# A decoder step on one core: the first norm inside the adaLN stage, norms of two tiles in turn, tile 0's expert slots split 68/24/24

## The chip, the cores and the metric

The kernel runs on one core of one Trainium2 chip. TensorE (PE, with its weight loads PEld), VectorE (DVE), ScalarE (ACT), GpSimd (POOL) and SyncE (SP) run their own instruction streams and meet at semaphores; 16 DMA engines move data between HBM and SBUF. SP, ACT and POOL issue transfers. The metric is the device time of one execution in microseconds, median over runs. All arithmetic is fp32.

## What is computed

One layer of a decoder for 512 prompt tokens and 8 sample tokens, width 2048. The reference, cut to what matters:

```python
def decoder_layer(x, c, wl, bufs):
    sh1, sc1, gt1, sh2, sc2, gt2 = ada_mod(c, w_ada, b_ada)     # silu(c) @ w_ada + b_ada, six vectors
    h = rms_norm(x, norm_g[0]) * (1 + sc1) + sh1
    mix, kv_rows, gv = token_mixers(h, w_in, ...)                # h @ w_in, three attention groups, a gated MLP
    x = x + gt1 * rms_norm(mix @ w_out, norm_g[1])
    h = rms_norm(x, norm_g[2]) * (1 + sc2) + sh2
    x = x + gt2 * rms_norm(peer(h, w_q, sub_keys, expert_u, expert_v), norm_g[3])
    return x, kv_rows, gv
```

`peer` scores every token against product keys, picks 8 x 16 = 128 experts per token, and sums `gate * gelu(h . expert_u[e]) * expert_v[e]` over them. Each expert is one 2048-wide row of `expert_u` and one of `expert_v`.

## The kernel before

Tokens are five tiles: four prompt tiles of 128 rows and one of the 8 samples. The work runs in stages, each closed by a barrier over all engines, and stages hand tensors on through HBM scratch (`mods_d`, `proj_d`, `mix_d`, `x1_d`, `h2_d`, `scores_d`):

1. **ada** (0 to 101 us): `silu(c)` is turned, then `silu(c) @ w_ada` is made for the first 4 of 12 chunks of `w_ada` (1024 columns each; two make one of the six vectors SH1, SC1, GT1, SH2, SC2, GT2, in that order). A chunk is loaded in four parts of 2 MB on SP's queue into two buffers (`Modulation.load`), multiplied (`multiply`), biased and scaled by the norm's gain on DVE (`fold`), and stored to `mods_d` (`store`).
2. **proj1** (to 388): tile 0 and the samples. SP loads x, the vectors SC1 and SH1 (prompt rows broadcast to 128 partitions, `load_mods`), the first two of 22 `w_in` chunks of 256 columns, then four `w_ada` parts. Norm per tile: ACT Square and Sqrt, DVE reciprocal, scale, shift, PE turns, ACT copies to `hT`. Then per chunk c: the product (`TurnedProduct`: weights stationary, result turned back), and one part of 6 further `w_ada` chunks (24 parts, the last three after the last product). On SP each chunk's `w_in` load (c + 2), then the `w_ada` part (c + 4), then the store of the result.
3. **mix1** (to 510): attention and gated MLP of those tiles.
4. **out1** (to 638): `mix @ w_out` in 8 chunks, then the residual norm: vectors GT1, SC2 and SH2 are loaded over the weight buffer `w` once the last product has read it; per tile, one after the other: Square and root of y, gate and add x (`x1`), Square and root of x1, scale and shift (`h2`), PE turn, ACT copy to `hT`.
5. **route1** (to 754): `h @ w_q` and the key scores, with the last 2 chunks of `w_ada`.
6. **front2** (to 1529): tiles 1 to 3: norm, 44 steps of 128 columns of `w_in` (a chunk of 256 is loaded for every two steps; the load of chunk c is issued when step 2c - 3 is done), from step 20 on attention units between the matmuls (one a step from step 20 to 35, two from 38 on, six after the last step). In between, tile 0's expert slots: one slot is a gather of 128 rows of `expert_u` and one of `expert_v` (1 MB each) issued by POOL into a ring of four buffers, a DVE dot product (`Slots.dot`), gelu and gate on ACT (`weigh`), and a DVE add (`add`). 84 of tile 0's 128 slots run here, two in each of the first 42 steps.
7. **out2** (to 1783): as out1 for three tiles, without turned product: 24 products (8 chunks x 3 tiles) into three PSUM banks, ACT copies each to y. 16 slots in four rounds: ACT does two `weigh` in every three copies, ahead of the copy.
8. **route2** (to 1984): 16 products and 16 slots, one `weigh` ahead of each copy.
9. **expert** (to 4070): the remaining 12 slots of tile 0, 128 slots each of tiles 1 to 3, the samples' slots, and the last norm. It is the same code before and after.

What each engine runs is an order written out by hand; an engine waits at each instruction for the semaphores named there, and whatever stands behind waits too. In out2, `chunk_pair` on ACT is `weigh`, wait for the product, copy; DVE's `sum_round` is dot 0, then for j = 0 to 3: dot j + 1, add j; POOL's `gather_round` issues both gathers of buffer j once the slot in it has been added. PE's product of tile t in chunk c waits for the copy of the same bank in chunk c - 1.

## Time and profile before

| | us |
|---|---|
| median of 3 runs | 4076.63 (4066.76 to 4080.12) |
| profiled execution | 4072.08 |
| its span | 4070.0 |
| granted TensorE clock, share of full speed | 0.914 |
| PE busy, share of span | 3043.4, 75% |
| DVE | 2128.9, 52% |
| POOL | 1276.8, 31% |
| ACT | 872.8, 21% |
| HBM read and written | 1434.4 MB and 39.9 MB |

The profile is of one execution. Engine shares over the whole span mix stages with different limits, so the useful views are those cut by stage: the windows view gives the busy time of each engine, the granted clock, the DMA engines' busy share and the rate in a stretch; the timeline gives each instruction with its start, its length and, in brackets, how long its engine stood idle before it and what ended that; the DMA view gives the median time from issue to landing.

### The profile page before, as it was taken

What the parts mean: (1) busy time and instruction counts of PE and PEld (TensorE: products, weight loads), DVE (VectorE), ACT (ScalarE), POOL (GpSimd) and SP (SyncE); (2) the same over time, 40 slices, a digit from 0 to 9 for tenths busy, and PEclk for the clock granted to TensorE, in tenths of its full rate; (3) what the DMA queues carried; (4) which work ended last, traced back from release to release, by engine and by line L of the source; (5) the groups of instructions that cost most, each with busy time, mean ns of one, the idle gap of its engine ahead of it and who ended that gap; (6) DMA issues with size and microseconds to landing.
All of it is one profiled execution on the core that took longest, in us unless ns stands there. A gap on an engine that the chain in (4) does not pass through costs nothing.

```text
span 4070.0 us, 34839 instructions
## 1 busy us (share of the span) xinstructions
PE 3043.4 (75%) x11618; PEld 1662.3 (41%) x11618; DVE 2128.9 (52%) x3278; ACT 872.8 (21%) x2174; POOL 1276.8 (31%) x1126
## 2 busy tenths in 40 slices
PE   4696466558799898849787777777777777777775
PEld 1675365434455467735432232232332333222221
DVE  1111611377697653344355655556667665555553
ACT  0100111211144351120122222222222222222212
POOL 0001000144366312203344443333444443343432
PEclk8798587778899899969999999999999999999998
DMA  8998568699999877858699999999999999999997
GB/s 335 371 400 317 176 220 284 228 412 340 381 363 380 337 246 283 300 190 305 266 422 421 422 422 421 422 421 421 422 422 422 422 421 422 421 422 422 422 421 315
DMA packets 406883, 1471.07 MB, mean 361 GB/s; under 512 B 43397, under 2 KB 231149, under 8 KB 265957
## 3 DMA queue, kind: packets, MB, share of 16 engines
q0 software_dynamic: 152784, 1098.41, 65.6%
q1 hardware_dynamic: 229138, 357.85, 24.8%
q10 hardware_dynamic: 24844, 13.33, 1.1%
q8 instruction: 65, 1.06, 0.1%
q14 instruction: 52, 0.43, 0.0%
HBM read 1434.43 MB, written 39.86 MB: 362 GB/s over the span
## 4 chain that ended last, share of the span: by engine, by line
issue 24%; POOL 13%; DMA 12%; DVE 1%; ACT 0%; POOLq 0%; PE 0%; SPq 0%; DVEq 0%; ACTq 0%; PEldq 0%
DMA slots_u<-in_expert_u_dram,experts 11%; POOL slots_u L2087 6%; POOL exp_v_more L2088 4%; POOL slots_v L2088 3%; DMA slots_u<-in_expert_u_dram,exp_experts_s 1%; DVE slots_u L535 0%; DMA exp_gain_s<-mods_d 0%; DVE exp_y L2109 0%; POOLq L2083 0%; DVE exp_y L2110 0%; PE exp_acc L2285 0%; ACT exp_acc L2187 0%; ACT exp_y L2186 0%; ACT L2189 0%; DVE exp_onehot L1832 0%
## 5 line engine op out<-in xcount | busy, mean ns | idle before, releaser
L2237 PE MATMUL exp_acc<-slots_v,exp_diag 128*128 128x512 f32 x1600 | 757.0, 618 | 260.7 <-ACT exp_diag L2177 251.0
L2237 PE MATMUL exp_acc<-exp_v_more,exp_diag 128*128 128x512 f32 x1568 | 743.7, 624 | 221.9 <-ACT exp_diag L2177 218.7
L535 DVE CUSTOM_DVE_ANT_0 slots_u<-slots_u,exp_h_odd 128x2048 f32<-128x2048 f32 x256 | 586.7, 2292 | 537.3 <-DMA slots_u<-in_expert_u_dram,experts 534.7
L2087 POOL DMA_INDIRECT slots_u<-in_expert_u_dram,experts x392 | 383.0, 977 | 1059.3 <-DVE slots_dots L535 970.3
L535 DVE CUSTOM_DVE_ANT_0 slots_u<-slots_u,slots_h 128x2048 f32<-128x2048 f32 x256 | 585.0, 2290 | 245.8 <-DMA slots_u<-in_expert_u_dram,experts 213.6
L2237 PEld LDWEIGHTS exp_acc<-slots_v,exp_diag 128*128 128x128 f32 x1600 | 296.2, 194 | 721.3 <-ACT exp_diag L2177 409.2
L1588 PE MATMUL front_low<-front_hT,front_w 128*128 128x384 f32 x1408 | 499.9, 505 | 115.6 <-DMA front_w<-in_w_in_dram 111.3
L2237 PEld LDWEIGHTS exp_acc<-exp_v_more,exp_diag 128*128 128x128 f32 x1568 | 296.0, 197 | 668.2 <-issue 451.2
L541 ACT ACTIVATE slots_gelu<-slots_dots 128x1 f32<-128x1 f32 x520 | 105.5, 203 | 1632.3 <-DVE slots_dots L535 1620.4
L522 POOL DMA_INDIRECT slots_u<-in_expert_u_dram,experts x120 | 242.5, 2020 | 670.6 <-DVE slots_sum L555 637.1
L555 DVE SCALAR_TENSOR_TENSOR slots_sum<-slots_v,slots_weight,slots_sum 128x2048 f32<-128x2048 f32 x116 | 272.0, 2345 | 241.8 <-ACT slots_weight L548 241.8
L1588 PEld LDWEIGHTS front_low<-front_hT,front_w 128*128 128x128 f32 x1408 | 266.3, 196 | 289.1 <-DMA front_w<-in_w_in_dram 116.8
L2088 POOL DMA_INDIRECT slots_v<-in_expert_v_dram,experts x196 | 234.9, 1198 | 60.2 <-issue 60.2
L1969 PE MATMUL route_acc<-hT,route_w 128*128 128x136 f32 (+1 forms) x1024 | 232.6, 390 | 24.3 <-DMA route_w<-in_w_q_dram 24.3
L2088 POOL DMA_INDIRECT exp_v_more<-in_expert_v_dram,experts x196 | 187.2, 955 | 61.9 <-issue 61.9
L1969 PEld LDWEIGHTS route_acc<-hT,route_w 128*128 128x128 f32 x1024 | 161.2, 195 | 97.7 <-DMA route_w<-in_w_q_dram 28.1
L322 PE MATMUL proj_product_acc<-proj_hT,proj_w 128*128 128x136 f32 x1408 | 174.9, 283 | 14.9 <-DMA proj_w<-in_w_in_dram 14.3
L322 PEld LDWEIGHTS proj_product_acc<-proj_hT,proj_w 128*128 128x128 f32 x1408 | 168.5, 192 | 25.7 <-DMA proj_w<-in_w_in_dram 22.8
L523 POOL DMA_INDIRECT slots_v<-in_expert_v_dram,experts x120 | 166.6, 1388 | 36.8 <-issue 36.8
L1766 PE MATMUL out_acc<-out_w,hT 128*128 128x256 f32 x768 | 168.6, 383 | 5.4 <-DMA out_w<-in_w_out_dram 5.4
L2177 ACT ACTIVATE exp_diag<-ident,slots_weight 128x128 f32<-128x128 f32 x396 | 158.9, 401 | 12.9
L1766 PEld LDWEIGHTS out_acc<-out_w,hT 128*128 128x128 f32 x768 | 147.7, 192 | 26.1 <-issue 5.6
(357 smaller groups left out, 2362.1 us busy)
## 6 DMA issues: line engine op xcount, KB each, us to landing
proj_ada_w<-in_w_ada_dram SPq DMA_DIRECT2D x24, 2048.0 KB, 16.6
proj_w<-in_w_in_dram SPq DMA_DIRECT2D x22, 2048.0 KB, 13.5
front_w<-in_w_in_dram SPq DMA_DIRECT2D x22, 2048.0 KB, 27.9
ada_ada_w<-in_w_ada_dram SPq DMA_DIRECT2D x16, 2048.0 KB, 24.1
out_w<-in_w_out_dram SPq DMA_DIRECT2D x16, 2048.0 KB, 8.5
route_w<-in_w_q_dram SPq DMA_DIRECT2D x16, 2048.0 KB
route_ada_w<-in_w_ada_dram SPq DMA_DIRECT2D x8, 2048.0 KB, 19.3
slots_u<-in_expert_u_dram,experts POOLq DMA_INDIRECT x512, 17.3
```

The source lines that it names most:

```text
L322: last = self.nc.tensor.matmul(self.acc[b][:, 0:self.W], self.w[:, j, k, b * P:(b + 1) * P], self.hT[:, k, :], start=(k == 0), stop=(k == ...
L522: pool.indirect_dma_start(self.u[:, j], None, self.U, at).then_inc(self.u_in[j], 16)
L523: pool.indirect_dma_start(self.v[:, j], None, self.V, at).then_inc(self.v_in[j], 16)
L535: self.nc.vector.tensor_tensor_reduce(u, u, h2, 1.0, 0.0, ALU.mult, ALU.add, self.dots[:, e:e + 1])\
L555: self.nc.vector.scalar_tensor_tensor(self.sum[:], self.v[:, j], self.weight[:, j:j + 1], self.sum[:], ALU.mult, ALU.add).then_inc(self.v_ ...
L1588: last = nc.tensor.matmul(acc[s % 2][:, 0:W], w[:, c % 2, k, s % 2 * P:(s % 2 + 1) * P], hT[:, k], start=(k == 0), stop=(k == KD - 1))
L1766: last = nc.tensor.matmul(acc[t][0:n, 0:CK], hT[:, k, c:c + n], w[:, j, k, :], start=(k == 0), stop=(k == KD - 1))
L1969: last = nc.tensor.matmul(acc[b][:, 0:W], w[:, j, k, b * P:(b + 1) * P], hT[:, k, :], start=(k == 0), stop=(k == KD - 1))
L2087: pool.indirect_dma_start(slots.u[:, j], None, slots.U, at).then_inc(slots.u_in[j], 16)
L2088: pool.indirect_dma_start(v_of(k % VR), None, slots.V, at).then_inc(v_in[k % VR], 16)
L2177: nc.scalar.activation(diag[:, e], ident[:], ACT.Copy, scale=slots.weight[:, j:j + 1])\
L2237: last = nc.tensor.matmul(acc[:, c * N:(c + 1) * N], lhsT, rows[:, c * N:(c + 1) * N], **flags)
```

## The change

- `w_ada`'s 12 chunks are split 4/4/2/2 over ada, proj1, out1 and route1 (before 4/6/2 over ada, proj1, route1). proj1 has one part in each of its first 16 chunks, out1 one in each of its 8; out1 makes SC2.
- Square, root, scaling by the root and turning of x for tile 0 and the samples stand in the ada stage, ahead of the `w_ada` products on PE; x is loaded ahead of `w_ada` on SP, x_sample on ACT's queue. The vectors SC1 and SH1 are turned on PE at the stage's end, copied to SBUF, and applied to the turned x on DVE: prompt rows by one `tensor_scalar` with two per-partition operands for each of 16 blocks, samples by two `tensor_tensor`. `hT` and `w` live across both stages; the first two `w_in` chunks are loaded by SP at the end of ada's queue. proj1 begins with its products.
- out1 and out2: GT1 and SC2 have buffers of their own. x and GT1 are loaded during the products, SC2 too in out2; in out1 SC2 is loaded after its store. SH2 is loaded after the last product as before. The norms run in the order of `steps`, part 0 (gate) and part 1 (scale) of different tiles in turn.
- Tile 0's slots before the expert stage are 68 + 24 + 24 in place of 84 + 16 + 16. In front2 they are spread over all 44 steps; out2 has one `weigh` ahead of every copy, route2 three to every two copies. The loops concerned are written out instead of looped.

```diff
-ADA_FIRST, ADA_SECOND = 2 * Modulation.PER, 3 * Modulation.PER
-ADA_THIRD = Modulation.CHUNKS - ADA_FIRST - ADA_SECOND
+ADA_FIRST, ADA_SECOND, ADA_THIRD, ADA_FOURTH = 4, 4, 2, 2
...
 def modulation_stage(...)
         @block.sync
+            sp.dma_start(x[:], x_prompt[0, 0:P]).then_inc(x_in, 16)
             for i in range(ada.count):
                 for q in range(ada.PARTS):
                     ada.load(sp, i, q)
+            for j in range(2):
+                sp.dma_start(w[:, j], w_in[0].rearrange("(k p) n -> p k n", p=P)[:, :, j * CK:(j + 1) * CK])\
+                  .then_inc(w_ready[j], 16)
...
         @block.scalar
+            for t, (rows, n, col) in enumerate(tiles):
+                if t:
+                    act.wait_ge(turned, 1)
+                    act.dma_start(rows, x_sample.rearrange("b s d -> (b s) d")).then_inc(x_in, 16)
...
+                nc.scalar.activation(low[0:n].rearrange("p a k -> p (a k)"), rows, ACT.Square,
+                                     accum_out=stat[0:n, 0, t:t + 1]).then_inc(squared, 1)
...
+                nc.scalar.activation(stat[0:n, 1, t:t + 1], stat[0:n, 0, t:t + 1], ACT.Sqrt, bias=eps[0:n],
+                                     scale=1.0 / D).then_inc(rooted, 1)
+            for t, (rows, n, col) in enumerate(tiles):
+                for q in range(4):
+                    act.wait_ge(x_turned, 4 * t + q + 1)
+                    nc.scalar.copy(hT[:, 4 * q:4 * q + 4, col:col + n], psX[:, (4 * t + q) % 3, :, 0:n])\
+                        .then_inc(psX_free, 1)
             ada.store(act)
+            act.wait_ge(m_turned, 1)
+            nc.scalar.copy(modsT[:].rearrange("p i g b r -> p g i (b r)"), mods_turned).then_inc(m_set, 1)
             ada.wait_stored(act)
...
         @block.tensor
+            for t, (rows, n, col) in enumerate(tiles):
+                pe.wait_ge(scaled, t + 1)
+                turn(nc, pe, rows, n, psX, ident, psX_free, x_turned, 4 * t)
             pe.wait_ge(condT_ready, 1)
+            pe.wait_ge(squared, 2)
             for i in range(ada.count):
                 for q in range(ada.PARTS):
                     ada.multiply(pe, i, q)
+            pe.wait_ge(ada.folded, ada.count)
+            for i in range(ada.count):
+                for g in range(ada.SIDE):
+                    rows = ada.rows(g)
+                    for b in range(2):
+                        last = nc.tensor.transpose(mods_turned[:, g, i, b * ROWS:(b + 1) * ROWS],
+                                                   ada.mods[rows, i, b * P:(b + 1) * P], ident[rows, rows])
...
         @block.vector
+                nc.vector.tensor_scalar(rows, rows, stat[0:n, 2, t:t + 1], None, ALU.mult).then_inc(scaled, 1)
             for i in range(ada.count):
                 ada.fold(dve, i)
+            dve.wait_ge(m_set, 1)
+            dve.wait_ge(psX_free, 8)
...
+            nc.vector.tensor_tensor(of_samples, of_samples, of_all(SC1)[:, :, 0:NS], ALU.mult).then_inc(applied, 1)
+            for k in range(KD):
+                nc.vector.tensor_scalar(hT[:, k, 0:P], hT[:, k, 0:P], block_of(SC1, k)[:, NS:ROWS], block_of(SH1, k)[:, NS:ROWS],
+                                        ALU.mult, ALU.add)
...
 def projection_stage(...)
-        parts_at = lambda c: range(c, c + 1) if c < CHUNKS - 1 else range(c, PARTS)
+        parts_at = lambda c: range(c, min(c + 1, PARTS))
...
-            load(0)
-            load(1)
             for n in range(ada.PARTS):
                 ada.load(sp, 0, n)
...
-FRONT_SLOTS = 84
+FRONT_SLOTS = 68
+OUT_ROUNDS, ROUTE_ROUNDS = 6, 6
...
-    PER, BUSY = 2, FRONT_SLOTS // 2
+    slots_at = lambda s: range(FRONT_SLOTS * s // STEPS, FRONT_SLOTS * (s + 1) // STEPS) if s < STEPS else ()
...
 def output_stage(...)
-        vec = {GT1: [quarter(0, 0)], SC2: [quarter(0, 1)], SH2: [quarter(1, 0)]}
+        vec = {GT1: [m.sb("vec_gate", [P, D])[:]], SC2: [m.sb("vec_scale", [P, D])[:]], SH2: [quarter(1, 0)]}
...
+        steps = [(0, 0), (0, 1), (1, 0), (0, 2), (1, 1), (1, 2)] if NTL == 3 else [(0, 0), (0, 1), (1, 0), (1, 1)]
...
+            for c in range(CHUNKS):
...
+                sp.dma_start(w[:, c % 2], w_view[:, :, c * CK:(c + 1) * CK]).then_inc(w_ready[c % 2], 16)
+                if ada:
+                    ada.load(sp, c // ada.PARTS, c % ada.PARTS)
+                if c == 2:
+                    load_x()
+                if c == 4:
+                    load_mods(sp, mods_d, GT1, vec[GT1], mod_in[GT1])
+                if c == 5 and not ada:
+                    load_mods(sp, mods_d, SC2, vec[SC2], mod_in[SC2])
...
-            for s in (GT1, SC2, SH2):
-                load_mods(sp, mods_d, s, vec[s], mod_in)
+            load_mods(sp, mods_d, SH2, vec[SH2], mod_in[SH2])
+            if ada:
+                ada.wait_stored(sp)
+                load_mods(sp, mods_d, SC2, vec[SC2], mod_in[SC2])
...
                     for t, (at, n, _) in enumerate(tiles):
-                        if slots and t < R // 2:
-                            slots.weigh(act, base + i, R // 2 * j + t)
+                        k = NTL * (2 * i + j) + t
+                        slots.weigh(act, base + k // R, k % R)
                         act.wait_ge(acc_full[j], NTL * i + t + 1)
...
 def routing_stage(...)
-                        if slots:
-                            slots.weigh(act, base + i, R // 2 * j + b)
+                        for k in range(3 * (2 * i + j) + b, 3 * (2 * i + j) + 2 * b + 1) if slots else ():
+                            slots.weigh(act, base + k // R, k % R)
                         act.wait_ge(acc_full[b], 2 * i + j + 1)
```

## Rows read from the trace of the kernel before

**Rows 1.** Windows view: stretch, engines' busy us (instructions), granted clock, DMA share, GB/s.
```profile
12.00:90.00 78.00, 43.16 (x480) 14.84 (x480) 6.70 (x16) 0.00 (x0) 0.00 (x0) 0.82 1.01 399
138.00:378.00 240.00, 224.71 (x2264) 192.82 (x2263) 34.10 (x120) 14.01 (x56) 0.00 (x0) 0.99 1.01 382
522.00:590.00 68.00, 65.41 (x543) 63.64 (x543) 6.81 (x29) 4.36 (x16) 0.00 (x0) 0.98 0.68 221
590.00:638.00 48.00, 5.83 (x34) 5.05 (x32) 19.95 (x16) 13.45 (x21) 0.00 (x0) 0.53 0.34 116
651.00:740.00 89.00, 78.81 (x778) 68.83 (x777) 5.29 (x13) 4.37 (x16) 0.00 (x0) 0.98 0.96 340
811.00:1101.00 290.00, 210.14 (x646) 122.26 (x645) 227.13 (x316) 47.85 (x131) 131.45 (x82) 0.86 0.97 379
1101.00:1348.00 247.00, 229.44 (x912) 138.09 (x913) 192.99 (x236) 108.13 (x194) 137.92 (x62) 0.94 0.99 374
1550.00:1719.00 169.00, 168.41 (x768) 147.66 (x768) 66.43 (x44) 14.65 (x53) 46.86 (x32) 0.98 0.81 295
1719.00:1783.00 64.00, 11.20 (x49) 9.83 (x48) 28.84 (x18) 22.26 (x32) 0.00 (x0) 0.56 0.39 156
1799.00:1964.00 165.00, 164.85 (x507) 96.62 (x506) 64.02 (x41) 13.23 (x46) 44.02 (x30) 0.99 0.77 279
2200.00:3900.00 1700.00, 1286.84 (x2726) 507.75 (x2724) 1042.20 (x1819) 399.08 (x1139) 683.84 (x673) 0.97 1.01 422
```
**Rows 2.** Timeline, DVE and PE, from adaLN to proj1: start, length, instruction, idle before.
```profile
95.20 1.70 DVE L199 SCALAR_TENSOR_TENSOR ada_ada_mods<-ada_ada_mods,ada_ada_gains 9x256 f32<-9x256 f32 x4
...
119.25 2.35 DVE L473 SCALAR_TENSOR_TENSOR proj_x<-proj_x,proj_stat,proj_scale 128x2048 f32<-128x2048 f32 x1 [9.16 <-DMA proj_shift<-mods_d]
...
137.57 10.18 PE L322 MATMUL proj_product_acc<-proj_hT,proj_w 128*128 128x136 f32 x64 [0.28 <-ACT proj_hT L449]
```
**Rows 3.** Timeline, PE, the last chunks of proj1.
```profile
352.67 3.97 PE L322 MATMUL proj_product_acc<-proj_hT,proj_w 128*128 128x136 f32 x32 [0.77 <-DMA proj_w<-in_w_in_dram]
...
363.48 3.97 PE L322 MATMUL proj_product_acc<-proj_hT,proj_w 128*128 128x136 f32 x32 [0.85 <-DMA proj_w<-in_w_in_dram]
...
371.53 5.37 PE L173 MATMUL proj_ada_acc<-proj_ada_w,condT 128*9 128x256 f32 x96
```
**Rows 4.** Timeline, DVE, the start of out1's norm.
```profile
602.70 0.16 DVE L1740 RECIPROCAL out_stat<-out_stat 128x1 f32<-128x1 f32 x1 [11.80 <-DMA out_vec_s<-mods_d]
```
**Rows 5.** Timeline of the front: ACT after steps 34 and 35, PE in step 38.
```profile
1333.80 0.48 ACT L1302 COPY front_colT<-front_low 128x384 f32<-128x384 f32 x1 [0.20 <-PE front_low L1588]
...
1347.79 0.48 ACT L1302 COPY front_colT<-front_low 128x384 f32<-128x384 f32 x1 [0.20 <-PE front_low L1588]
...
1387.19 4.21 PE L1588 MATMUL front_low<-front_hT,front_w 128*128 128x384 f32 x6 [18.02 <-DMA front_w<-in_w_in_dram]
```
**Rows 6.** DMA view, 811 to 1100 us, then 1550 to 1719: issues, KB, median us to landing.
```profile
front_w<-in_w_in_dram SPq DMA_DIRECT2D x9, 2048.0 KB, 33.6
...
slots_u<-in_expert_u_dram,experts POOLq DMA_INDIRECT x41, 10.0
...
out_w<-in_w_out_dram SPq DMA_DIRECT2D x6, 2048.0 KB, 8.3
...
slots_u<-in_expert_u_dram,experts POOLq DMA_INDIRECT x16, 6.8
```
**Rows 7.** Timeline, ACT, DVE and SP in out2's norm.
```profile
1723.18 0.29 ACT L1715 ACTIVATE out_stat<-out_stat,out_eps 128x1 f32<-128x1 f32 x1
...
1728.82 0.16 DVE L1740 RECIPROCAL out_stat<-out_stat 128x1 f32<-128x1 f32 x1 [20.03 <-DMA out_w<-mods_d]
...
1738.67 2.29 DVE L1747 TENSOR_TENSOR out_y<-out_y,out_w 128x2048 f32<-128x2048 f32 x1
...
1747.57 0.16 DVE L1740 RECIPROCAL out_stat<-out_stat 128x1 f32<-128x1 f32 x1 [6.61 <-ACT out_stat L1715]
...
1747.34 0.33 SPq L1670 DMA_DIRECT2D out_xin<-in_x_prompt_dram  x1
```

More of the change, by code:

```diff
@@ L1370, in _ @@
                     take(s - 1)
[L1371 to L1372 removed]
+                own = slots_at(s)
+                if own:
+                    slots.weigh(act, own[0] // R, own[0] % R)
                 if s >= 3 and B.kind(s - 3) == "u":
@@ L1730, in _ @@
             if product:
-                repeat(dve, CHUNKS // 2, chunk_pair)
+                for i in range(CHUNKS // 2):
+                    chunk_pair(i)
+                    if ada and i % 2:
+                        ada.fold(dve, i // 2)
             if slots:
-                repeat(dve, CHUNKS // 2, lambda i: slots.sum_round(dve, base + i))
+                repeat(dve, OUT_ROUNDS, lambda i: slots.sum_round(dve, base + i))
             chain = Chain(dve, chain_v)
-            dve.wait_ge(mod_in, 16 * sum(len(v) for v in vec.values()))
```

275 lines of the change are left out of this document (140 added, 135 removed).

## The prediction, made before the changed kernel ran

> **What bounds the kernel now.** I read the windows view first, cut at the stage borders that the SP queue's timeline shows. The expert stage, half the span, runs its DMA engines full at 422 GB/s [rows 1]; its gathers are untouched, so it keeps its length and only starts earlier or later. Everything to be won lies before 2000 us, where three states alternate. Saturated DMA: the adaLN stage (399 GB/s), proj1 (382), the first twenty steps of the front stage (379 GB/s, PE busy 210 of 290 us). TensorE at its own pace: out2 (168 of 169 us, DMA 295 GB/s) and route2 (all 165 us, 279 GB/s). Neither: the norms between stages, 590 to 638 us (PE 6 of 48 us, DMA 116 GB/s) and 1719 to 1783 us (PE 11 of 64, DMA 156 GB/s). The timelines then give the chain inside each stretch [rows 2 to 5, 7], the DMA view the landing times [rows 6].
>
> One slot is two gathers of 128 rows of 8 KB, 2.1 MB; a chunk of w_in, w_out or w_q and one part of w_ada are also 2.1 MB each. At 382 to 422 GB/s [rows 1] one such piece costs 5.0 to 5.5 us. The sum is made against the profiled execution: 4070.0 us span, 4072.1 us in all, 4.5 below the median of the three runs.
>
> **First norm in the adaLN stage, two w_ada chunks moved to out1.** Today the last fold ends at 96.9 us, and the first product of proj1 starts at 137.6 [rows 2]: the vectors are stored, read back as 128-row broadcasts (the norm waits for them till 119.2), and the norm of each tile follows in line. After it, x is squared, scaled and turned while w_ada streams. PE starts its w_ada products some 10 us later; the two w_ada buffers hold eight parts, 42 us of loading, so DMA never waits for that. What stays on the path: 1 MB of x ahead of w_ada on SP's queue, 2.6 us (bounds 0 to 5); 32 small transposes of the vectors, one copy, 18 short DVE operations, at 0.1, 0.5 and 0.2 to 0.3 us about 9 us (bounds 5 to 16: these shapes are not in the trace; the upper end takes each DVE operation at a quarter of the 2.35 us of the 2048-column one in [rows 2]). Work ends near 109 instead of 101, and products start at about 110, since the first two w_in chunks load behind w_ada in the gap where DMA now falls idle. That is 27 us earlier.
>
> proj1 itself is DMA-bound: 10.8 us per chunk, a wait for w_in ahead of each [rows 3]. From 110 us the queue holds four w_ada parts (21 us) and then the third w_in chunk, so PE does two chunks and waits till about 139; twelve chunks at 10.8 follow, to about 268 (chunk 14), two at the 9.9 us of PE (8.05 for product and turn, 5.37 / 3 = 1.8 for a w_ada part, [rows 3]), and the last six without w_ada at 8.3. End: 338 instead of 378, **-39 us** (bounds -33, each chunk at 10.8 for two more, to -45).
>
> **out1** takes the eight parts over: 2 us of PE each and 4.2 MB per chunk. Today its eight chunks take 68 us at 221 GB/s [rows 1]. After, PE alone needs 8 x 9.9 = 79; DMA, with x and one broadcast vector, 16 x 5.4 + 5 = 91 from a start 12 us before PE's, and the last product takes 8 us where its w_out chunk is in 5 us before DMA's end: 82 to 84, +15. The norm after it runs from 590 to 638 now [rows 1], and begins with DVE waiting for vectors till 602.7 [rows 4]. With gate loaded early and the two tiles in turn, DVE's eight operations of 2.3 us stand nearly back to back. Added ahead: ACT waits for the fold of the last w_ada chunk (7 us after the product, 1.9 us of w_ada and two folds of 1.7) and issues its stores before the first Square, and behind ACT wait both roots. Scale (SC2) is stored and re-read, about 10 us, beside the first two DVE passes. I get 37 instead of 49, -12; without cover for SC2 +5. **Net +4** (bounds -4 to +12).
>
> **Front: 68 slots instead of 84.** Steps 0 to 19 now hold 40 slots, after it 30.9; 9.1 slots are 19 MB of 110. At the same 379 GB/s 290 us become 240 (-50; bounds: PE's 210 busy us, near 215 with its waits, -75, and route1's 340 GB/s, -23). Steps 20 to 35 lose 7.3 slots, 15 MB of 92: DMA would need 206 us, but PE needs 13.99 us a step when it waits for nothing [rows 5], 224. I take 228 for 247: -19 (bounds -10 to -23). Steps 36 to 43 hold as many slots as before (12.4 for 12), only spread to the end; the 18.0 us stall for w_in in step 38 [rows 5] comes with six slots queued in the three steps before; with 4.6 I expect a third of it, less 2 us for the gelu tables reloaded in steps 42 and 43: -10 (bounds -16 to +3). Tail: one more add, +2. **-77 us** (bounds -28 to -112).
>
> **out2 and route2: eight slots more each.** Out2's 24 products set the time, now with one weigh ahead of each copy on ACT. Behind a late weigh wait the copy and, three products on, PE. The ring of four buffers gives a gather about 13.5 us (three products of 6.9, less gather issue, dot and add, 7.2) to land; it lands in 6.8 there today, in 10.0 in the saturated front [rows 6]: fits. DMA: 24 slots, six w_out chunks, two x tiles, two vectors are 67 MB, of which the last three slots (6 MB) may land in the norm: 61 MB in 165 us, 370 GB/s: what the front holds. I take **+5** (bounds 0 to 20). route2: 8.4 MB per chunk of 20.6 us, no x or vectors: **+2** (0 to 12).
>
> Norms of out2: 18.8 us a tile today, 64 in all, 5.3 of it between the first root (1723.5) and the vectors (1728.8) [rows 1, 7]. Gate and scale are loaded during the product; DVE holds 4 x 2.35 + 0.4 = 9.8 us per tile. New order on DVE: gate 0, gate 1, scale 0, gate 2, scale 1, scale 2, beginning 4 us after the last copy, as the first root does now [rows 7]. What is late next: x of tile 2. Its load waits for the stores of tile 0 (6.4 us today, from the end of its norm at 1741.0 to the load at 1747.3 [rows 7]), lands about 5 us later, and the gate-2 add with all DVE work behind it waits some 9 us. End: 4 + 29.4 + 9 + 4.4 for the last turn = 47. **-16** (bounds -10, if the route gathers delay that load, to -23).
>
> Sum: -39 + 4 - 77 + 5 + 2 - 16 = -121: 4072 becomes 3951, and as a median 3951 + 4.5, **3956 us**.
>
> **Rivals.** *The front keeps more of its length.* If steps 0 to 19 lose half of what DMA's share says (weights of the next chunk still land late, 33.6 us in [rows 6]), steps 20 to 35 only 10 and the stall stays, the front gives 34: 3999. Against it: the stretch moves 379 GB/s throughout, so bytes set it. Chance 0.16.
> *Out2 and route2 become DMA-bound at a lower rate.* route1, with w_q and w_ada and DMA 0.96 busy, moved only 340 GB/s [rows 1]; at that rate out2's 61 MB take 179 (+14), route2's 57 MB 167 (+2) and the front's first steps 267 (-23 only): 3992. For it: 1 KB rows of weights are in both. Against: proj1 with 1 KB rows reached 382. Chance 0.08. The Trainium skill's "DMA: Bandwidth & Descriptors", Specifications, gives about 358 GB/s as the limit of HBM for one core, and by it this rival would hold in milder form, near 3970. The 422 GB/s of the expert stage stands against that limit.
> *Slower: the weights of out2 and route2 come late behind the gathers.* In the saturated front a chunk of weights needs 33.6 us from issue to landing, in out2 8.3 [rows 6]; a chunk is asked for 20.7 us ahead. Should 33.6 hold there too, six chunks in each stage are 13 us late, 155 us together: 3956 + 148 = 4104. It decides against the change from a landing of 31 us on (121 / 12 = 10 us late). Against it: in the front a pair of steps took 29 us with four slots; here it is three in 20.7. Chance 0.03.
> *The change doesn't do what it says at the start*: the vectors' turn and the sixteen scalings take as long as the chain they replace: 27 us lost, 3983. Chance 0.03.
> *Better*: the front reaches TensorE's floor (215 + 224) and the stall goes whole: 3925. Chance 0.09.
>
> **How the numbers follow.** The forecast has the remaining 0.61, itself 3930 to 3980. The range 3915 to 4008 takes in all but the slower case and the far ends of the others. A difference under 0.3%, 12 us, can't be told from no change here; 0.02 for that (several bounds together), 0.03 slower, 0.95 faster.
>
> **What would show it.** Right: first proj1 product near 110 us, proj1's end near 338, the front from first dot to last block near 613 instead of 689, out2's copies still 6.9 us apart, 47 us from out2's last copy to its last turn, the expert stage as long as before. Wrong: DMA waits ahead of out2's or route2's products; steps of the front above 12 us on average before the attention begins; an x wait of tile 2 over 15 us.

## The result, and the profile after

The changed kernel takes 4002.48 us (median of four runs, 3998.13 to 4017.89) against 4078.24 for the kernel before: ratio 0.9835, 95% interval 0.9813 to 0.9857. Its profiled execution took 3998.13 us, span 3996.4. Profile against profile the change brings 73.6 us where 121 were forecast; by the ratio it is 67.

The windows view of the kernel after, cut at its own stages (columns as in [rows 1]):
```profile
12.00:96.00 84.00, 46.73 (x544) 19.95 (x544) 9.37 (x20) 5.04 (x11) 0.00 (x0) 0.82 1.03 400
150.00:275.00 125.00, 112.15 (x1119) 96.51 (x1109) 18.78 (x64) 8.00 (x34) 0.00 (x0) 0.99 1.05 384
491.00:577.00 86.00, 75.27 (x698) 65.95 (x698) 9.46 (x34) 3.81 (x14) 0.00 (x0) 0.92 1.06 374
590.00:620.00 30.00, 5.54 (x32) 5.05 (x32) 21.05 (x18) 13.44 (x21) 0.00 (x0) 0.50 0.31 112
811.00:1101.00 290.00, 244.12 (x780) 142.41 (x779) 210.02 (x330) 62.29 (x140) 105.95 (x67) 0.91 0.95 357
1472.00:1657.00 185.00, 176.74 (x768) 152.71 (x767) 103.26 (x68) 17.69 (x69) 71.96 (x48) 0.94 0.96 362
1657.00:1703.00 46.00, 10.83 (x49) 9.59 (x48) 28.39 (x18) 21.90 (x32) 0.00 (x0) 0.59 0.49 194
1718.00:1890.00 172.00, 170.74 (x524) 99.16 (x525) 101.08 (x67) 16.93 (x62) 79.08 (x48) 0.99 0.94 360
2200.00:3900.00 1700.00, 1295.20 (x2724) 512.21 (x2722) 1033.13 (x1782) 395.60 (x1134) 682.99 (x673) 0.97 1.01 422
```
The expert stage is as before, 422 GB/s. proj1's full stretch moves 384 GB/s, out1's products now fill DMA (1.06 busy, 374 GB/s; 0.68 and 221 before, [rows 1]), and out2's have DMA 0.96 busy instead of 0.81 and last 185 us instead of 169.

Two lines of TensorE's timeline at the start of proj1:
```profile
106.92 10.12 PE L391 MATMUL proj_product_acc<-hT,w 128*128 128x136 f32 x64 [6.58 <-PEq L58]
...
139.23 5.65 PE L391 MATMUL proj_product_acc<-hT,w 128*128 128x136 f32 x32 [8.94 <-DMA w<-in_w_in_dram]
```
The first product comes at 106.9 instead of 137.6 [rows 2], and the wait for the third chunk ends at 139.2, where the forecast had them about 110 and 139.

TensorE's timeline in out2: four pairs of chunks, each opened by a wait for weights:
```profile
1471.68 44.45 PE L1822 MATMUL out_acc<-out_w,hT 128*128 128x256 f32 x192 [4.13 <-DMA out_w<-in_w_out_dram]
1518.97 44.72 PE L1822 MATMUL out_acc<-out_w,hT 128*128 128x256 f32 x192 [2.84 <-DMA out_w<-in_w_out_dram]
1566.80 44.70 PE L1822 MATMUL out_acc<-out_w,hT 128*128 128x256 f32 x192 [3.11 <-DMA out_w<-in_w_out_dram]
1613.80 43.39 PE L1822 MATMUL out_acc<-out_w,hT 128*128 128x256 f32 x192 [2.31 <-DMA out_w<-in_w_out_dram]
```
The DMA view of that stretch, issues and median us to landing:
```profile
out_w<-in_w_out_dram SPq DMA_DIRECT2D x6, 2048.0 KB, 23.2
...
slots_u<-in_expert_u_dram,experts POOLq DMA_INDIRECT x24, 8.3
```
A chunk of w_out lands 23.2 us after its issue instead of 8.3 [rows 6]; it is asked for 20.7 us ahead.

ACT's copies around the second of these waits, and the windows view of the same 20 us:
```profile
1509.27 0.37 ACT L1730 COPY out_y<-out_acc 128x256 f32<-128x256 f32 x1 [6.11 <-PE out_acc L1822]
...
1516.17 0.37 ACT L1730 COPY out_y<-out_acc 128x256 f32<-128x256 f32 x1 [6.11 <-PE out_acc L1822]
...
1529.19 0.37 ACT L1730 COPY out_y<-out_acc 128x256 f32<-128x256 f32 x1 [12.22 <-PE out_acc L1822]
```
```profile
1509.00:1516.00 7.00, 7.00 (x34) 5.94 (x32) 4.56 (x3) 0.77 (x3) 3.18 (x3) 1.00 1.03 418
1516.00:1519.00 3.00, 0.16 (x2) 0.03 (x1) 1.99 (x1) 0.77 (x3) 0.80 (x1) 0.88 1.00 414
1519.00:1525.00 6.00, 6.00 (x14) 4.83 (x15) 0.36 (x1) 0.00 (x0) 1.87 (x2) 0.50 1.02 418
1525.00:1529.00 4.00, 4.00 (x20) 3.45 (x20) 0.00 (x0) 0.00 (x0) 0.00 (x0) 0.99 1.02 413
```
Two copies lie 13.0 us apart instead of 6.9, a loss of 6.1 for a wait of 2.84: after the wait the granted clock stands at 0.50, TensorE's lower level of 1.2 GHz, till about 1525, so that the product after the wait runs at half its pace. At the other two waits the copies lie 13.3 and 11.2 us apart; the three losses sum to 16.8 us, all that the products gained in length (16.9).

DVE in out2's norm:
```profile
1661.44 0.16 DVE L1791 RECIPROCAL out_stat<-out_stat 128x1 f32<-128x1 f32 x1 [7.93 <-ACT out_stat L1761]
...
1687.03 2.29 DVE L1795 TENSOR_TENSOR out_xin<-out_xin,out_y 128x2048 f32<-128x2048 f32 x1 [8.68 <-DMA out_xin<-in_x_prompt_dram]
```
The first root is taken 4.2 us after the last copy, the vectors are there, and the x of the third tile holds DVE for 8.7 us: as forecast (4 and 9). Last copy to last turn are 46 us, forecast 47.

TensorE in the front, ahead of step 4:
```profile
851.95 8.42 PE L1605 MATMUL front_low<-front_hT,front_w 128*128 128x384 f32 x19 [26.78 <-DMA front_w<-in_w_in_dram]
```
This wait, 24.2 us before the change, stands. The later ones shrank: the front's waits for w_in above 1.5 us sum to 44 us instead of 111.

**Stages of all kernels.** A stage begins with its first TensorE instruction; lengths run to the next stage's. "Out2 after" is the time from out2's last product to route2. One profile each.

| kernel | mix1 begins | out1 | front | out2's products | out2 after | route2 | ratio to before, 95% interval |
|---|---|---|---|---|---|---|---|
| before | 391.6 | 125.4 | 766.2 | 168.6 | 69.0 | 201.1 | 1 |
| after | 358.4 | 141.6 | 702.3 | 185.5 | 54.5 | 203.1 | 0.9835 (0.9813 to 0.9857) |
| after_2 | 358.9 | 141.2 | 700.7 | 186.0 | 54.8 | 203.4 | 0.9841 (0.9779 to 0.9904) |
| slots_84_16_16 | 362.6 | 141.6 | 761.8 | 167.7 | 55.6 | 199.8 | 0.9906 (0.9876 to 0.9936) |
| slots_72_20_24 | 359.9 | 141.4 | 711.8 | 178.4 | 54.3 | 203.2 | 0.9834 (0.9796 to 0.9871) |
| ada_4_6_0_2 | 384.7 | 111.2 | 709.0 | 195.4 | 54.7 | 202.5 | 0.9832 (0.9803 to 0.9861) |
| ada_4_5_1_2 | 372.1 | 124.5 | 699.7 | 194.9 | 55.1 | 202.7 | 0.9805 (0.9777 to 0.9834) |
| norm_back | 366.8 | 142.0 | 694.7 | 183.8 | 52.9 | 206.2 | 0.9907 (0.988 to 0.9935) |
| norm_back_2 | 367.0 | 141.8 | 699.8 | 202.9 | 52.9 | 212.2 | 0.9928 (0.9906 to 0.9949) |
| norm_back_3 | 367.4 | 141.9 | 699.6 | 191.4 | 52.9 | 208.7 | 0.987 (0.9812 to 0.9928) |
| norm_in_line | 358.8 | 151.3 | 699.7 | 194.4 | 65.4 | 202.9 | 0.9896 (0.9864 to 0.9928) |
| vectors_late | 359.8 | 137.3 | 703.2 | 192.7 | 59.1 | 200.7 | 0.9861 (0.9839 to 0.9882) |
| third_x | 359.8 | 140.4 | 698.0 | 191.8 | 44.7 | 207.3 | 0.9831 (0.9807 to 0.9854) |
| front_from_4 | 358.0 | 141.5 | 705.6 | 195.2 | 54.7 | 203.5 | 0.9864 (0.9839 to 0.9889) |
| two_queues | 358.0 | 141.8 | 694.6 | 189.9 | 54.8 | 201.3 | 0.9841 (0.9815 to 0.9867) |
| loads_last | 357.5 | 142.3 | 699.1 | 183.8 | 54.6 | 204.1 | 0.9807 (0.979 to 0.9825) |
| three_mends | 371.9 | 122.7 | 702.3 | 182.1 | 44.3 | 203.4 | 0.9765 (0.9747 to 0.9782) |
| mends_fill | 372.4 | 123.2 | 702.9 | 183.0 | 43.1 | 206.2 | 0.978 (0.9755 to 0.9804) |
| mends_fill_5 | 372.4 | 121.8 | 697.1 | 174.2 | 44.8 | 204.8 | 0.9778 (0.9748 to 0.9807) |
| mends_aligned | 365.3 | 119.2 | 698.4 | 179.1 | 43.8 | 199.8 | 0.9626 (0.9612 to 0.9639) |

Stages up to out1 repeat within some 2 us where their code is the same, but for slots_84_16_16, where mix1 begins 4 us late. Out2's products do not: three profiles of one kernel (norm_back) have 183.8, 202.9 and 191.4. So single profiles judge a stage, and the ratios the sum.

### The profile page after: what moved, and what is told of

Its sections match the earlier page's. It is cut to its first block, busy times and chain, and to the rows that moved or that the text cites. A ratio compares the mean times of both kernels' runs of the same rounds, so it can differ in the third digit from the quotient of the medians.

```text
span 3996.4 us, 34700 instructions
## 1 busy us (share of the span) xinstructions
PE 3067.9 (77%) x11650; PEld 1682.4 (42%) x11650; DVE 2125.6 (53%) x3294; ACT 870.9 (22%) x2175; POOL 1258.2 (31%) x1130
## 4 chain that ended last, share of the span: by engine, by line
issue 24%; POOL 14%; DMA 13%; DVE 1%; ACT 0%; POOLq 0%; PE 0%; SPq 0%; DVEq 0%; ACTq 0%; PEldq 0%
DMA slots_u<-in_expert_u_dram,experts 11%; POOL slots_u L2146 6%; POOL exp_v_more L2147 4%; POOL slots_v L2147 3%; DMA slots_u<-in_expert_u_dram,exp_experts_s 1%; DVE slots_u L547 0%; DMA exp_gain_s<-mods_d 0%; DVE exp_y L2168 0%; POOLq L2142 0%; DVE exp_y L2169 0%; PE exp_acc L2344 0%; ACT exp_acc L2246 0%; ACT exp_y L2245 0%; ACT L2248 0%; DVE exp_onehot L1889 0%
## 5 line engine op out<-in xcount | busy, mean ns | idle before, releaser
L2146 POOL DMA_INDIRECT slots_u<-in_expert_u_dram,experts x392 | 383.3, 978 | 1056.6 <-DVE slots_dots L547 967.1
L534 POOL DMA_INDIRECT slots_u<-in_expert_u_dram,experts x120 | 228.4, 1903 | 681.5 <-DVE slots_sum L567 633.7
L391 PE MATMUL proj_product_acc<-hT,w 128*128 128x136 f32 x1408 | 178.0, 286 | 31.7 <-DMA w<-in_w_in_dram 24.4
L391 PEld LDWEIGHTS proj_product_acc<-hT,w 128*128 128x128 f32 x1408 | 171.8, 196 | 40.8 <-DMA w<-in_w_in_dram 32.0
L1822 PE MATMUL out_acc<-out_w,hT 128*128 128x256 f32 x768 | 177.3, 396 | 12.4 <-DMA out_w<-in_w_out_dram 12.4
L2236 ACT ACTIVATE exp_diag<-ident,slots_weight 128x128 f32<-128x128 f32 x396 | 158.9, 401 | 12.9
## 6 DMA issues: line engine op xcount, KB each, us to landing
out_w<-in_w_out_dram SPq DMA_DIRECT2D x16, 2048.0 KB, 18.6
```

Source lines behind the costliest of these rows:

```text
L391: last = self.nc.tensor.matmul(self.acc[b][:, 0:self.W], self.w[:, j, k, b * P:(b + 1) * P], self.hT[:, k, :], start=(k == 0), stop=(k == ...
L534: pool.indirect_dma_start(self.u[:, j], None, self.U, at).then_inc(self.u_in[j], 16)
L1822: last = nc.tensor.matmul(acc[t][0:n, 0:CK], hT[:, k, c:c + n], w[:, j, k, :], start=(k == 0), stop=(k == KD - 1))
L2146: pool.indirect_dma_start(slots.u[:, j], None, slots.U, at).then_inc(slots.u_in[j], 16)
L2236: nc.scalar.activation(diag[:, e], ident[:], ACT.Copy, scale=slots.weight[:, j:j + 1])\
```

## The experiments

**The split of the slots.**
```diff
-FRONT_SLOTS = 68
-OUT_ROUNDS, ROUTE_ROUNDS = 6, 6
+FRONT_SLOTS = 84          # slots_72_20_24: 72 and 5, 6
+OUT_ROUNDS, ROUTE_ROUNDS = 4, 4
```
In out2 and route2 the slots are spread evenly over the products.

> The changed kernel with the old split of tile 0's slots alone: 84 in the front, 16 in out2, 16 in route2; its profile spans 3996 us. Theory A: in out2 it is the eight more slots that hold the weights back (three waits of TensorE of 2.3 to 3.1 us, each followed by a product of twice its length), and the front gained 64 us by the split. Then out2's products take 169 us again instead of 185.5, route2 loses 2, the front gains 64: 3996 + 64 - 16.5 - 2 = 4042. Theory B: out2's products are longer through the vectors and weighs that the change put among them, whatever the slots: they stay above 180 us, and the span is 4056. The forecast's own numbers (front 77, out2 5, route2 2) would give 4066.

> The changed kernel with the slots split 72, 20, 24. Theory A: out2 is bound by bytes, 67 MB in 185 us; without 8.4 MB of them its DMA needs 150 us at the 392 GB/s of its full stretches, TensorE 166, so the waits go and out2's products take 168 to 170; the front takes four slots at 4 us each, 16: 3996 + 16 - 16 = 3996, no change in all. Rival: the weights are late because they queue behind gathers, not for the sum of bytes: TensorE still waits 2 to 3 us at each second chunk, out2 stays at 180 or more, and the span is about 4010.

With 16 slots the windows view of out2's products shows TensorE busy throughout, with x and vectors among the weights as in the changed kernel:
```profile
1537.00:1704.00 167.00, 166.86 (x767) 146.27 (x765) 68.57 (x44) 16.40 (x57) 48.97 (x32) 0.99 0.83 300
```
So it is the slots that hold the weights back. Sixteen slots cost the front 59 us (3.7 each; 64 expected), and their going there saves out2 18 and route2 3. That the span is 4042.1, as expected, is in part luck: route1 began 4.7 us late, for which the edit gives no reason. With 20 slots two of the waits are still there (TensorE's timeline in out2 of slots_72_20_24):
```profile
1530.85 44.33 PE L1823 MATMUL out_acc<-out_w,hT 128*128 128x256 f32 x192 [3.68 <-DMA out_w<-in_w_out_dram]
1577.56 83.49 PE L1823 MATMUL out_acc<-out_w,hT 128*128 128x256 f32 x384 [2.38 <-DMA out_w<-in_w_out_dram]
```
58.7 MB in 178 us are 329 GB/s, below the 392 that the changed kernel's out2 moves at its fullest. The rival holds in part: two of its waits are there, and the products take 178.4, neither the 168 to 170 of theory A nor the 180 or more of the rival. The weights come late beside gathers though the bytes would fit. Front +9.5 and out2 -7 nearly cancel.

**Where the w_ada parts lie.**
```diff
-ADA_FIRST, ADA_SECOND, ADA_THIRD, ADA_FOURTH = 4, 4, 2, 2
+ADA_FIRST, ADA_SECOND, ADA_THIRD, ADA_FOURTH = 4, 6, 0, 2   # ada_4_5_1_2: 4, 5, 1, 2
```


> The changed kernel with the two w_ada chunks back in proj1: split 4, 6, 0, 2, none in out1. Theory A: each w_ada part costs its 2.1 MB of DMA in the stage that has it, 5.5 us where DMA is the bound; proj1 has its last six chunks at 8.9 us, so there eight parts cost only about 19 us (its end 366 instead of 347), while in out1 they cost 29: 3996 + 19 - 29 = 3986. Rival, the forecast's own prices (proj1 +20, out1 -15): 4001.

> The changed kernel with one w_ada chunk in out1 and five in proj1: split 4, 5, 1, 2. Theory A (bytes where DMA is the bound): proj1 +8, four of its last chunks at 11.2 instead of 8.9 us; out1's DMA has 27 MB instead of 36, at 374 GB/s under TensorE's own 75 us, so its products take 75 to 78 instead of 97, and its norm starts some 4 us sooner after the last product since the last fold no longer stands there: 3996 + 8 - 20 - 4 = 3980. Rival, a part costs the same wherever it stands: 3996.

Back in proj1 the two chunks cost 26.3 us at mix1's start (1.7 of it from the adaLN stage), and out1 gets 30.4 shorter: route1 begins at 620.9 instead of 625.3, with one chunk moved at 619.6. Moving both to out1 was a loss of 4 to 6 us; theory A had the sign. The ratios don't show it alone, since in both kernels out2's products took ten longer; TensorE's timeline in out2 of ada_4_6_0_2 has one wait of another size:
```profile
1557.10 43.75 PE L1822 MATMUL out_acc<-out_w,hT 128*128 128x256 f32 x192 [17.87 <-DMA out_w<-in_w_out_dram]
```

**The first norm.** norm_back has the adaLN stage and proj1's norm of the kernel before, all else as changed; norm_back_2 and norm_back_3 are the same kernel again, after_2 the changed kernel again.

> The changed kernel with the first norm back in proj1 as before (vectors stored, read back, tile after tile), the w_ada split 4, 4, 2, 2 and all else as changed. Theory A: proj1 is a matter of bytes, and the old chain left DMA idle for little: two w_in chunks and four w_ada parts land during it. The first product comes at 137.6 again, 31 us later, but then four chunks run at TensorE's 9.9 us without a wait and the end of the products comes at about 359 instead of 347: 3996 + 12 = 4008, so the norm is worth 12 and the moved parts bring the rest. Theory B, TensorE's start decides: proj1's products last 240 us as in both kernels, their end is 377: 4026.

> The kernel with the first norm back in proj1, profiled again. Theory A: the norm itself is worth 8 us (proj1's products end at 354) and the rest of the 30 is in out2 and the front, whose waits vary (out2's products 195 instead of 184, the front 10 longer): a profile of about 4030 shows proj1's end at 354 again. Theory B: proj1 varies, and in the usual execution its products last longer, so that they end near 377.

> The same kernel as norm_back_2, once more, for the spread: theory A, proj1's products end at 354 within 2 us in all three profiles; theory B, they end at 354 in one and near 377 in others.

> The changed kernel, profiled again. Expected, if its first profile was a good execution: all stages up to route1 within 2 us of the first profile, out2's products at 190 to 195 with one wait of 13 us or more, the span at 4000 to 4010. Rival: out2's products at 185 again, with three waits of 2 to 3 us.

TensorE's timeline at the start of proj1 in norm_back:
```profile
135.37 10.01 PE L321 MATMUL proj_product_acc<-proj_hT,proj_w 128*128 128x136 f32 x64 [0.28 <-ACT proj_hT L448]
...
147.37 3.97 PE L321 MATMUL proj_product_acc<-proj_hT,proj_w 128*128 128x136 f32 x32
```
29 us later at the first product, but no wait follows, since four w_ada parts and two chunks landed meanwhile. mix1 begins at 366.8, 367.0 and 367.4: putting the norm back costs 8.6 us at the end of proj1, not 27, and the parts moved out of proj1 bring the other 25 of its 33. The 8.6 is net of something else: norm_back also has the old address of the w_in buffer, at which DMA is faster (last experiment, 5.3 us in proj1). At equal addresses the earlier norm would bring some 14, an estimate from 8.6 and 5.3. The 30 us by which other executions of norm_back are longer lie mostly in out2 and route2: 19 and 6 of the 31 between its first two profiles. By the ratios norm_back is 14 to 38 us behind the changed kernel; why it is more than proj1's 8.6 stays open. after_2 repeats the first profile in every stage, so the rival held: three waits (3.0 to 4.2 us), 186.0.

**The norms of out1 and out2.**
```diff
-        steps = [(0, 0), (0, 1), (1, 0), (0, 2), (1, 1), (1, 2)] if NTL == 3 else [...]
+        steps = [(part, t) for t in range(NTL) for part in range(2)]     # norm_in_line
```
```diff
-                if c == 4:
-                    load_mods(sp, mods_d, GT1, vec[GT1], mod_in[GT1])
...
+            load_mods(sp, mods_d, GT1, vec[GT1], mod_in[GT1])   # vectors_late: after the last product
```


> The changed kernel with the norms of out1 and out2 tile after tile again; the vectors stay early. If it is the order that brought the norms' gain: a tile costs 18.8 us in line, three of them 56 and some 2 more for the first root, so out2's last copy to last turn goes from 46 to about 58 (+12, the x of the third tile now hidden), and out1's last product to last turn from 31 to about 41 (+10): 3996 + 22 = 4018. Rival: the early vectors brought it, and the order is worth no more than 5 in all: 4001.

> The changed kernel with gate and scale of out1 and out2 asked for after the last product again. If loading them early is worth what the forecast took (the first gate operation 5.3 us earlier in out2): out2's norm +5, out1's 0 to 2, since there the first root comes only 9 us after the product: 4003. Rival: they cost as much in out2's product as they bring in its norm (2 MB less there, 5 us): 3996. Single profiles of out2's products spread over 10 us, so it is the time from the last copy to the first gate operation that decides: 4 us now, 9 to 10 if the first holds.

The order is worth 9.7 us in out1 and 10.9 in out2. DVE's first gate operation in out2 of vectors_late:
```profile
1668.22 2.35 DVE L1790 SCALAR_TENSOR_TENSOR out_y<-out_y,out_stat,out_vec_gate 128x2048 f32<-128x2048 f32 x1 [4.33 <-DMA out_vec_gate<-mods_d]
```
Early vectors are worth 4.6 us there, near the 5.3 forecast; in out1 they cost 4.3, since its products are 4.5 shorter without the gate's load. That out2's products took 192.7 here is within their spread.

**The x of the third tile.**
```diff
+        x_at = lambda t: xin[:, t] if t < 2 else quarter(0, 0)
...
+                if j == 0 and NTL > 2:
+                    sp.dma_start(x_at(2), x_rows[2]).then_inc(third_in, 16)
```


> The changed kernel, out2 loading x of its third tile into half of the even weight buffer as soon as the last even chunk's products are done, not into the first tile's buffer behind its stores. If the 8.7 us for which DVE waits for that x are on the path: out2's norm 46 becomes 37, 3996 - 9 = 3987. Rival: the next wait (stores of the last two tiles at the stage's end, turns) takes them: 3994 or more.

DVE's add of the third tile follows its gate operation with no wait, and out2 after its products takes 44.7 us instead of 54.5:
```profile
1676.47 2.35 DVE L1795 SCALAR_TENSOR_TENSOR out_y<-out_y,out_stat,out_vec_gate 128x2048 f32<-128x2048 f32 x1
1678.86 2.29 DVE L1797 TENSOR_TENSOR out_w<-out_w,out_y 128x2048 f32<-128x2048 f32 x1
```
Route2 is 4 longer and the products 6: by the ratio nothing is gained alone.

**The front's remaining wait.**
```diff
+    START = 4
-    slots_at = lambda s: range(FRONT_SLOTS * s // STEPS, ...) if s < STEPS else ()
+    slots_at = lambda s: range(FRONT_SLOTS * (s - START) // (STEPS - START), ...) if START <= s < STEPS else ()
```


> The changed kernel with the 68 slots of the front spread over steps 4 to 43 instead of 0 to 43. Theory A: what is left of the front's excess is one wait, 26.8 us of TensorE ahead of step 4, for a w_in chunk asked for about 40 us before; the gathers set off again by each finished slot of steps 0 to 3 keep the DMA engines taken (412 to 418 GB/s). Without slots there the ring of four fills once (8.4 MB, 20 us) and then stands still, so the chunk lands in time: the wait goes, some 8 of it comes back in later steps, which hold 1.7 slots instead of 1.55: 3996 - 18 = 3978. Theory B: bytes alone set these steps; what is not moved in steps 0 to 3 is paid for later: 3993 to 4000.

The wait of 27 us goes, and others come (TensorE's timeline):
```profile
872.34 9.31 PE L1606 MATMUL front_low<-front_hT,front_w 128*128 128x384 f32 x22 [5.77 <-DMA front_w<-in_w_in_dram]
...
978.74 9.01 PE L1606 MATMUL front_low<-front_hT,front_w 128*128 128x384 f32 x22 [13.32 <-DMA front_w<-in_w_in_dram]
```
The waits for w_in sum to 38 instead of 44 us, TensorE's idle time ahead of the attention units' matmuls on front_arena rises from 6 to 18, and the front takes 705.6 against 702.3: theory B. Work held back in the first steps is paid for later.

**Out2's weights: a second queue, another order.**
```diff
+                act.dma_start(*half_of(c + 2, 1))      # two_queues: half of each chunk by ACT, after its last copy
```
```diff
-                if c == 2:
+                if c == (CHUNKS - 1 if slots else 2):  # loads_last: x; gate and scale likewise
                     load_x()
```


> The changed kernel, half of each w_out chunk of out2 loaded through ACT's DMA queue, half through SP's. Out2's products took 185 to 195 us in three profiles of the same code, with 61 to 67 MB moved at 329 to 362 GB/s. Theory A: the weights are late because they stand in one queue of 1 KB rows beside gathers of 8 KB rows, not for want of bandwidth (67 MB at the 392 GB/s of the full stretches are 171 us); two queues give them twice the share: TensorE's waits of 2.3 to 17.9 us go, out2's products take 172 or less, 3996 - 14 = 3982. Theory B: bytes set the stage: the products stay at 185 or more, 3996 or above, since what the weights gain the gathers lose.

> The changed kernel; in out2 the loads of x (2 MB), gate and scale (2 MB) are asked for right after the last w_out chunk instead of after the third, fifth and sixth. In six profiles with 24 slots TensorE's waits in out2 summed to 8.3, 22.8, 22.1, 20.8, 20.3 and 18.1 us; the long ones, 13.4 to 17.9 us, stand at the chunk whose load lies behind x in SP's queue. Theory A: this order makes them; now they go, the products take 172 to 180 us instead of 186 to 195, the 4 MB land in the 41 us that are left, and the norm begins as before: against 3996 to 4010, 3985. Theory B: bytes set the stage: products as before, or a wait for x or gate takes their place in the norm: 3996 or more.

TensorE's timeline in out2, first of two_queues, then of loads_last:
```profile
1541.84 43.70 PE L1829 MATMUL out_acc<-out_w,hT 128*128 128x256 f32 x192 [13.36 <-DMA out_w<-in_w_out_dram]
1590.31 64.43 PE L1829 MATMUL out_acc<-out_w,hT 128*128 128x256 f32 x288 [4.77 <-DMA out_w<-in_w_out_dram]
```
```profile
1511.54 43.21 PE L1822 MATMUL out_acc<-out_w,hT 128*128 128x256 f32 x192 [2.38 <-DMA out_w<-in_w_out_dram]
1557.65 64.11 PE L1822 MATMUL out_acc<-out_w,hT 128*128 128x256 f32 x288 [2.90 <-DMA out_w<-in_w_out_dram]
1624.56 23.99 PE L1822 MATMUL out_acc<-out_w,hT 128*128 128x256 f32 x96 [2.80 <-DMA out_w<-in_w_out_dram]
```
The second queue does not bring the weights sooner: halves of a chunk landed after 18.6 and 22.4 us, and products took 189.9. The Trainium skill's "DMA: Bandwidth & Descriptors", "Issuing engines are not separate DMA queues", says that transfers started by different engines run on the same sixteen DMA engines and interleave; this run agrees. The order matters: in six profiles a wait of 13.4 to 17.9 us stood at the fourth chunk, whose load lies behind x in SP's queue. With x and the vectors behind the last chunk no wait of out2 is above 4.3, here and in the four kernels built on it. The order makes long waits likely, not certain: of the other six profiles with 24 slots and x ahead, after, after_2 and norm_back have none, norm_back_2 has 9.4 at the fourth chunk and 15.7 at the seventh, which stands behind the scale vector, norm_back_3 7.9 at the sixth, and front_from_4 9.6 at the third, which stands behind neither. The short ones stay, the products take 183.8, the ratio is 0.9807: theory A in part.

**The mends together, and what the short waits cost.** three_mends is ada_4_5_1_2, loads_last and third_x in one. mends_fill and mends_fill_5 add to it eleven and five matmuls whose results nobody reads:
```diff
+                    for _ in range(5 if not product and i and not j else 0):
+                        nc.tensor.matmul(psT[:, 0, 0:2].rearrange("p a b -> p (a b)"), hT[:, 0, 0:P], flat(hT[:, 1:2, 0:CK]), start=True, stop=True)
                     pe.wait_ge(w_ready[j], 16 * i + 16)
```


> The changed kernel with one w_ada chunk in out1 and five in proj1, out2's x and vectors asked for behind its last weights, and x of its third tile in the even weight buffer. Theory: out1 and proj1 together -4, out2's products -10, its norm -9: 3996 - 23 = 3973 (against the two profiles of 4000 and more, 3980). Rival: what out2 gains is paid in route2, where the gathers' backlog then lies: 3985 to 3992.

> The kernel of the three mends (3977 us, span 3975), in which TensorE still waits 2.3, 2.9 and 2.4 us in out2, and each time two copies lie 12.9 to 13.0 us apart instead of 6.9: after the wait the granted clock stands at 0.50 for some 6 us. Added: eleven matmuls of 128x256, 2.4 us in all, whose results nobody reads, ahead of the wait at the third, fifth and seventh chunk. Theory A: of the 6.1 us that each wait costs the clock takes 3.3; with TensorE busy it stays at 1.00, and out2's products take 172 instead of 182: span 3965. Theory B: bytes set the pace of each pair of chunks; a faster product only waits longer for the next chunk: 182 as before, span 3975.

> The kernel of the three mends with five matmuls of 128x256 instead of eleven ahead of the third, fifth and seventh chunk of out2, 2.2 us of work by the last run's rows (4.75 us for eleven). Theory A, the clock: with TensorE busy through most of the wait the clock stays at 1.00, a gap costs the 2.3 to 2.9 us until the weights land and no more, and out2's products take 174 to 177 instead of 182. Theory B, bytes: what the product gains the next wait takes: 181 to 183.

three_mends takes 3977.18 us. Its span of 3975.5 is near the theory's 3973, by other parts: route1 begins 8.5 us earlier (4 expected), out2's products are 3.4 shorter (10), its norm 10 (9). In its out2 the copies lie 11.1 to 11.8 us apart at a wait, not the 12.9 that the expectation named. TensorE's timeline at the first of these waits, and the windows view behind it:
```profile
1510.12 43.26 PE L1824 MATMUL out_acc<-out_w,hT 128*128 128x256 f32 x192 [2.33 <-DMA out_w<-in_w_out_dram]
```
```profile
1510.00:1513.00 3.00, 2.88 (x7) 2.32 (x8) 1.01 (x1) 0.00 (x0) 0.94 (x1) 0.50 1.02 392
1513.00:1516.00 3.00, 3.00 (x15) 2.60 (x14) 0.00 (x0) 0.00 (x0) 0.94 (x1) 0.95 1.03 396
```
Eleven matmuls turned out to take 4.75 us, as long as what they should save; five take 2.3. TensorE's timeline and windows in out2 of mends_fill_5:
```profile
1502.02 2.32 PE L1815 MATMUL out_psT<-hT 128*128 128x256 f32 x10
1504.18 41.60 PE L1826 MATMUL out_acc<-out_w,hT 128*128 128x256 f32 x192
```
```profile
1502.00:1505.00 3.00, 3.00 (x15) 2.65 (x15) 1.94 (x1) 0.77 (x3) 0.85 (x1) 1.00 0.93 298
1505.00:1508.00 3.00, 3.00 (x15) 2.64 (x15) 0.41 (x1) 0.00 (x0) 1.51 (x2) 1.00 1.02 403
```
After the first chunk no wait is left, the clock stays at 1.00 at all three places, and the copies there lie 9.1 to 9.3 us apart, the product and the five matmuls: theory A. With eleven they lie 11.7 apart, again with no wait left and the clock at 1.00. Bytes would have put the next wait in their place. The products take 174.2 instead of 182.1; one profile each, but the gaps show where 7 of the 8 us come from. In the timed runs, 3976.6 against 3977.2, the 8 us can't be told.

**The address of the buffers.** From 150 to 260 us proj1 moved 399 GB/s before and 400 in norm_back, 386 to 387 in the changed kernel, in ada_4_6_0_2 and in three_mends. In the compiled programs the w_in buffer starts 192 bytes past a multiple of 256 of each partition in the latter, on a multiple in the former. The buffer of w_ada, the other load of proj1, lies the other way round: 64 bytes past a multiple before and in norm_back, on one in the latter. So the rate does not go with its address.
```diff
+        buffer("pad", [P, 16])     # ahead of the stages' buffers
+        buffer("pad", [P, 40])     # behind the slots' small ones
```


> The kernel of the three mends with two unused buffers of 64 and 160 bytes, which put the w_in, w_out and w_q buffers of every stage at a multiple of 256 bytes in each partition; in proj1, out1 and route1 they lay 192 past one, in the front, out2 and route2 32 past one. Theory A, the address sets the 3%: proj1 moves 400 GB/s again from 150 to 260 us (387 without), its products end 5 us sooner, and route1, at 330 to 340 GB/s before, gains too: 3975 - 10 = 3965 or less. Theory B, the address does nothing: 387 GB/s, 3975.

Windows view of mends_aligned, proj1 and the expert stage:
```profile
150.00:260.00 110.00, 102.95 (x1044) 88.60 (x1047) 18.30 (x62) 7.74 (x33) 0.00 (x0) 1.00 1.06 401
2200.00:3800.00 1600.00, 1226.68 (x2600) 485.69 (x2601) 991.73 (x1727) 381.12 (x1085) 657.01 (x642) 0.97 1.01 427
```
401 GB/s, proj1 5.3 us shorter, route1 6.3, and out1, the front, out2 and route2 3.5 to 3.9 each. The gain nobody had in mind is in the expert stage: the gathers' buffers moved on multiples of 256 too, 427 GB/s instead of 422, 28.5 us less (span less the stage's start: 2082.4 and 2053.9). 3920.88 us, ratio 0.9626: the best of all kernels here. The Trainium skill's "DMA: Bandwidth & Descriptors", "How a descriptor splits into AXI transactions", says that a descriptor is cut into pieces of 256 bytes, and that one which does not start on a multiple of 256 starts at the boundary below it, where the bytes ahead of its start still cost time. This run agrees in its sign, for rows of 1 KB and of 8 KB. Only moves from 192 or 32 bytes past a multiple onto one were run; whether a smaller multiple than 256 would do is not shown.

## Why the prediction missed

The sign came as forecast, the sum did not: 73.6 us instead of 121. The median, 4002, is near the upper end of the range (4008) and above the 3930 to 3980 of the forecast's own case. Its terms, profile to profile:

| term | forecast | measured |
|---|---|---|
| adaLN and proj1, to mix1 | -39 | -33.2 |
| out1, net | +4 | +16.3 |
| front | -77 | -63.9 |
| out2, products | +5 | +16.9 |
| out2, norm and stage ends | -16 | -16.1 |
| route2 | +2 | +2.1 |
| mix1, route1, expert stage | 0 | +4.3 |

**The step that failed** is the pricing of stages that run close to full DMA: three terms, the front, out1 and out2's products, each fell 12 to 13 us short. Out1's is the one outside its own bounds (16 for -4 to +12). In out2 the mechanism was wrong, not just the size: "I take +5" asked whether the gathers land in time, and whether 61 MB fit into 165 us. Gathers did land (8.3 us, [rows 6] has 6.8 and 10.0). The weights didn't: 23.2 us against a lead of 20.7, and waits for weights ahead of out2's products are one of the forecast's own signs of being wrong. The forecast had such lateness only in its slower rival, with a landing of 33.6. So that rival's mechanism was at work in a smaller size; by its price, six chunks 2.5 us late, out2 would lose 15. That this is near the 17 measured is luck: there were three waits, not six, and the price of being late was not just the lateness. The waits of 2.3 to 3.1 us cost 4.3 to 6.4 each, the wait and the half clock behind it together; mends_fill_5 shows the clock's part, as it gives it back. That x and the vectors would stand ahead of weights in SP's queue was in the diff, and the forecast took their bytes alone.

**out1**: the products took 97 us, 28 more, where +15 was forecast. The 5.4 us per piece came from proj1; here the pieces came at 374 GB/s, after a slow start, until 577 us, ten later than worked out, and the last chunk's product and part followed whole. The norm's -12 became -13. Taking eight parts out of proj1 and putting them here was priced as a gain and is a loss of 5.

**adaLN and proj1**: first product and third chunk came as forecast. The twelve chunks came at 11.2 us instead of 10.8, 5 to 6 us, and mends_aligned shows the reason: the change itself moved the w_in buffer to an address at which DMA is 3% slower. That an earlier norm is worth 27 us was wrong as a picture: alone it brings 8.6, or some 14 at equal addresses, since the stage ends when its bytes have come.

**Front**: up to step 19's copy the stage brought 44 of the 50 us. From step 0's copy on, 281 us became 243: DMA moved 90 MB instead of 106, 16 less where 19 were forecast, and at 369 GB/s instead of 378. Steps 20 to 35 brought 16 of 19, the last steps and the tail 4 of 8. Each is within its bounds, all on the same side. The rival "the front keeps more of its length" (34) did not hold.

**Norms**: right in out2: the order 11 us, early vectors 4.6, 9 us of wait for the third tile's x, shown by third_x. In out1 the order brought 10; the gate's early load made the products 4.5 longer and brought the norm nothing.

**The other rivals.** DMA-bound at route1's 340 GB/s: out2 got the price of this rival (+17 for +14), but not by its rate: its full stretches moved 392 and 395 GB/s (1518 to 1566, 1566 to 1613 us of the profile). The Trainium skill's 358 GB/s ("DMA: Bandwidth & Descriptors", Specifications) were passed there as in the expert stage. That the change might not do what it says, and the better case, did not come.
